# Feed-forward of a two-layer decoder trunk: one plain tile ahead of 21 seven-product tiles, instead of two ahead of 20

### What does this kernel compute?

```python
    h = rmsnorm(x, norm_ffn)
    gu = h @ w_gate_up
    x = x + (jax.nn.silu(gu[..., :D_FF]) * gu[..., D_FF:]) @ w_down
```

### What was edited?

Tile 1 of gate and up becomes the first block. The down projection still takes two plain tiles, 0 and 1; a new constant NPD = 2 stands for that, and everything that counted the down side by NSTD (act_place, stores, loads, `act_high`, `act_low`, `act_sums`, rows of `pack_weights`) counts by NPD. Tile 1, though made by a block, is stored as a plain tile. Buffers `act_t` and the banks are kept by the tile's number f = NSTD + b. In the programs of DVE (first the hunks with `plain_gate`) and ACT (then those with `units_high` and `t_high`) the order at the start is changed, and PE (last) swaps the guards of the first two blocks' banks:

```diff
-NSTD = 2
+NSTD = 1
 NBS = FT - NSTD
+NPD = 2
...
             def ffn_blocks(L):
...
-                        act_sums(L, b)
+                        if NSTD + b >= NPD:
+                            act_sums(L, NSTD + b)
...
                         plain_gate(L, 0)
                         minus_t4(L)
                         t_low(L, 0, 1)
+                        t_low(L, 1, 0)
                         plain_up(L, 0)
-                        t_low(L, 1, 0)
                         t3(L)
                         t_low(L, 2, 2)
-                        plain_gate(L, 1)
-                        plain_up(L, 1)
                         t_low(L, 3, 3)
                         ffn_blocks(L)
...
                     elif what == "ffn":
-                        units_high(L, U_FFN + 2)
                         t_high(L, 0, 1, 4)
-                        plain_silu(L, 0)
-                        units_high(L, U_FFN + 3)
-                        t_high(L, 1, 0, 0)
-                        t_high(L, 2, 2, 12)
-                        store_plain(L, 0)
                         highs_ahead(L, 0)
                         highs_ahead(L, 1)
+                        t_high(L, 1, 0, 0)
+                        plain_silu(L, 0)
                         highs_ahead(L, 2)
                         highs_ahead(L, 3)
-                        plain_silu(L, 1)
+                        t_high(L, 2, 2, 12)
                         a.wait_ge(unit_done.sem, unit_done.at(L, U_DN))
                         t_high(L, 3, 3, 8)
                         highs_ahead(L, 4)
...
                         if i == 1:
-                            if b == 0:
-                                store_plain(L, 1)
-                            else:
-                                store_block(L, b - 1)
+                            store_tile(L, NSTD + b - 1)
...
             def block_products(L, b):
-                if b == 0:
+                if b == 1:
                     fill_read(0)
-                elif b == 1:
+                elif b == 0:
                     for name in (("row", 1, 0), ("row", 1, 1)):
                         pe.wait_ge(aux_read(name), aux_read_at(L, name))
...
-                        pe.wait_ge(act_ready.sem, act_ready.at(L, NSTD))
-                        plain_acts = [act_place(f) for f in range(NSTD)]
+                        pe.wait_ge(act_ready.sem, act_ready.at(L, NPD))
+                        plain_acts = [act_place(f) for f in range(NPD)]
```

More of the change, by code:

```diff
@@ L262, in build @@
     rows_d = nc.dram_tensor("rows_spill", (MH, S + NCH), F32, kind="Internal").ap()
-    act_d = nc.dram_tensor("act_spill", (P, NSTD, S), F32, kind="Internal").ap()
+    act_d = nc.dram_tensor("act_spill", (P, NPD, S), F32, kind="Internal").ap()
     sums_d = nc.dram_tensor("act_sums_spill", (P, 2 * DPARTS, 7, HALF), F32, kind="Internal").ap()
@@ L539, in act_place @@
         def act_place(k):
-            if k < NSTD:
+            if k < NPD:
                 return part_place((M_A11, M_A12)[k], 1)
-            q, i = divmod(k - NSTD, 7)
+            q, i = divmod(k - NPD, 7)
             return part_place(i, q % 2)
@@ L1085, in act_low, with act_sums @@
                 v.tensor_tensor(lo, whole, hi.bitcast(F32), ALU.subtract).then_inc(act_ready.sem, 1)
-            def act_sums(L, b):
-                p = b // 2
+            def act_sums(L, f):
+                p, odd = divmod(f - NPD, 2)
                 t = [t_four(j) for j in range(4)]
-                f = NSTD + b
                 for h in range(2):
                     v.wait_ge(act_made.sem, act_made.at(L, 2 * f + 2))
-                if b % 2 == 0:
+                if not odd:
                     v.wait_ge(sums_stored.sem, sums_stored.at(L, 16 * p))
@@ L1342, in ffn_down @@
                         if g == 0 and i in (0, 1):
-                            act_low(L, NSTD + 5 + i)
+                            act_low(L, NPD + 5 + i)
                         if g < NDB - 2 and (i >= 4) == (g % 2 == 0):
-                            act_low(L, NSTD + 7 * (g // 2 + 1) + (i - 4 if g % 2 == 0 else i + 3))
+                            act_low(L, NPD + 7 * (g // 2 + 1) + (i - 4 if g % 2 == 0 else i + 3))
                         elif g == NDB - 2:
@@ L1602, in store_plain, with store_tile, store_acts @@
                 a.dma_start(act_d[:, f, :], act_t[:, f % 2, :, :].rearrange("p h c -> p (h c)")).then_inc(plain_stored.sem, 16)
-            def store_block(L, b):
-                store_acts(L, b)
-                if b % 2:
-                    store_sums(L, b)
-            def store_acts(L, b):
-                p = b // 2
-                a.wait_ge(act_made.sem, act_made.at(L, 2 * (NSTD + b) + 2))
-                if b % 2 == 0:
+            def store_tile(L, f):
+                if f < NPD:
+                    store_plain(L, f)
+                else:
+                    store_acts(L, f)
+                    if (f - NPD) % 2:
+                        store_sums(L, f)
+            def store_acts(L, f):
+                p, odd = divmod(f - NPD, 2)
+                a.wait_ge(act_made.sem, act_made.at(L, 2 * f + 2))
+                if not odd:
                     a.dma_start(sums_d[:, p, 0, :], act_t[:, 0, 1, :]).then_inc(even_stored.sem, 16)
@@ L1642, in act_high @@
             def act_high(L, k):
-                if k < NSTD:
-                    a.wait_ge(plain_landed.sem, plain_landed.at(L, 16 * NSTD))
+                if k < NPD:
+                    a.wait_ge(plain_landed.sem, plain_landed.at(L, 16 * NPD))
                 else:
-                    q, i = divmod(k - NSTD, 7)
+                    q, i = divmod(k - NPD, 7)
                     a.wait_ge(act_landed[i].sem, act_landed[i].at(L, 16 * q + 16))
@@ L1667, in ffn_blocks @@
                             previous_read(L, b, 0)
-                            a.activation(act_t[:, b % 2, 0, :], x_bank, ACT.Copy).then_inc(copied.sem, 1)
+                            a.activation(act_t[:, (NSTD + b) % 2, 0, :], x_bank, ACT.Copy).then_inc(copied.sem, 1)
                         if i == 2:
                             previous_read(L, b, 1)
-                            a.activation(act_t[:, b % 2, 1, :], x_bank, ACT.Copy).then_inc(copied.sem, 1)
+                            a.activation(act_t[:, (NSTD + b) % 2, 1, :], x_bank, ACT.Copy).then_inc(copied.sem, 1)
                         if i == 3:
@@ L1697, in previous_read @@
             def previous_read(L, b, h):
-                if b < 2:
-                    a.wait_ge(plain_stored.sem, plain_stored.at(L, 16 * (b + 1)))
-                elif b % 2 == 0:
-                    a.wait_ge(act_summed.sem, act_summed.at(L, 4 * (b // 2 - 1) + (1 if h == 0 else 3)))
+                f = NSTD + b - 2
+                p, odd = divmod(f - NPD, 2)
+                if 0 <= f < NPD:
+                    a.wait_ge(plain_stored.sem, plain_stored.at(L, 16 * (f + 1)))
+                elif f >= NPD and not odd:
+                    a.wait_ge(act_summed.sem, act_summed.at(L, 4 * p + (1 if h == 0 else 3)))
                     if h == 1:
-                        a.wait_ge(even_stored.sem, even_stored.at(L, 16 * (b // 2)))
-                else:
-                    a.wait_ge(act_summed.sem, act_summed.at(L, 4 * (b // 2 - 1) + (2 if h == 0 else 4)))
-                    a.wait_ge(odd_stored.sem, odd_stored.at(L, 16 * (b // 2)))
+                        a.wait_ge(even_stored.sem, even_stored.at(L, 16 * (p + 1)))
+                elif f >= NPD:
+                    a.wait_ge(act_summed.sem, act_summed.at(L, 4 * p + (2 if h == 0 else 4)))
+                    a.wait_ge(odd_stored.sem, odd_stored.at(L, 16 * (p + 1)))
             def ple_high(c, h):
@@ L1728, in ffn_down @@
             def ffn_down(L):
-                act_high(L, NSTD)
-                store_acts(L, NBS - 1)
+                act_high(L, NPD)
+                store_acts(L, FT - 1)
                 for i in (1, 2):
-                    act_high(L, NSTD + i)
+                    act_high(L, NPD + i)
                 a.wait_ge(unit_done.sem, unit_done.at(L, U_DN + 1))
@@ L1736, in ffn_down @@
                 highs_ahead(L, 7 * NBS + 3)
[L1737 removed]
+                store_sums(L, FT - 1)
                 for i in range(3, 7):
[L1739 removed]
+                    act_high(L, NPD + i)
                 a.wait_ge(unit_done.sem, unit_done.at(L, U_DN + 2))
@@ L1751, in ffn_down @@
                             if (i >= 4) == (not second):
-                                act_high(L, NSTD + 7 * (q + 1) + (i + 3 if second else i - 4))
+                                act_high(L, NPD + 7 * (q + 1) + (i + 3 if second else i - 4))
                         highs_ahead(L, k + 6)
```

28 lines of the change are left out of this document (13 added, 15 removed).

### What did one profiled run look like?

One profiled execution on the slowest core, in us unless ns is written; L12 is line 12 of the kernel. 1 busy time (PEld: TensorE's weight loads), 2 busy tenths in 40 slices (PEclk: granted clock), 3 DMA queues, 4 the chain that ended last, 5 costly groups with the idle time before them and its releaser, 6 DMA issues.

```text
span 2437.8 us, 30233 instructions
## 1 busy us (share of the span) xinstructions
PE 2414.3 (99%) x11528; PEld 1992.8 (82%) x11528; DVE 1529.6 (63%) x1955; ACT 972.3 (40%) x1428; POOL 1212.8 (50%) x768
## 2 busy tenths in 40 slices
PE   8999999999999999999999999999999999999998
PEld 6888878888888878888878887888888888888886
DVE  8967846555444467675596778546545444776745
ACT  5323334433333343446333352335333333343553
POOL 2211212278788868882122112222888788698710
PEclk9999999999999999999999999999999999999999
DMA  4342222123233255332143322312223233545211
GB/s 174 102 100 59 74 76 96 35 91 108 95 121 108 87 186 165 126 125 70 39 158 98 81 57 70 98 59 69 88 90 108 92 119 112 190 146 165 78 52 69
DMA packets 108415, 245.92 MB, mean 101 GB/s; under 512 B 35688, under 2 KB 44136, under 8 KB 104432
## 3 DMA queue, kind: packets, MB, share of 16 engines
q1 hardware_dynamic: 60880, 126.90, 17.0%
q10 hardware_dynamic: 47392, 117.09, 14.5%
HBM read 179.43 MB, written 51.41 MB: 95 GB/s over the span
## 4 chain that ended last, share of the span: by engine, by line
PE 60%; DVE 2%; ACT 1%; issue 0%; POOL 0%; ACTq 0%; DVEq 0%; POOLq 0%
PE proj L2194 9%; PE proj L2196 9%; PE proj L2195 9%; PE proj L2292 3%; PE proj L2291 3%; PE proj L2290 3%; PE proj L2258 3%; PE aux L2258 3%; PE proj L2256 3%; PE aux L2256 3%; PE aux L2257 3%; PE proj L2257 3%; PE aux L2292 2%; PE aux L2291 2%; PE aux L2290 2%; DVE h_lo L622 0%
## 5 line engine op out<-in xcount | busy, mean ns | idle before, releaser
L2146 POOL TENSOR_TENSOR w_lo<-w_raw,w_hi 128x1024 fp32r<-128x1024 f32 x98 | 255.6, 2609 | 932.0 <-ACT w_hi L1579 919.4
L2194 PE MATMUL proj<-h_hi,w_hi 128*128 128x512 f32 x1376 | 547.0, 398 | 1.4 <-POOL w_lo L2146 0.9
L2196 PE MATMUL proj<-h_lo,w_hi 128*128 128x512 f32 x1376 | 536.5, 390 | 0.0
L2195 PE MATMUL proj<-h_hi,w_lo 128*128 128x512 f32 x1376 | 536.4, 390 | 0.0
L2153 POOL TENSOR_TENSOR w_lo<-w_raw,w_hi 128x512 fp32r<-128x512 f32 x180 | 273.9, 1525 | 119.5 <-ACT w_hi L1561 119.5
L2153 POOL TENSOR_TENSOR w_lo<-turns,w_hi 128x512 fp32r<-128x512 f32 x180 | 268.6, 1494 | 89.2 <-ACT w_hi L1561 89.2
L2194 PEld LDWEIGHTS proj<-h_hi,w_hi 128*128 128x128 f32 x1376 | 258.7, 188 | 58.6 <-issue 4.8
L2195 PEld LDWEIGHTS proj<-h_hi,w_lo 128*128 128x128 f32 x1376 | 258.8, 188 | 54.3 <-issue 2.9
L2196 PEld LDWEIGHTS proj<-h_lo,w_hi 128*128 128x128 f32 x1376 | 258.6, 188 | 54.3
L1561 ACT ACTIVATE w_hi<-turns 128x512 fp32r<-128x512 f32 x180 | 113.1, 628 | 227.9 <-PE proj L2258 99.1
L1561 ACT ACTIVATE w_hi<-w_raw 128x512 fp32r<-128x512 f32 x180 | 112.3, 627 | 223.7 <-PE aux L2258 93.2
(11 more groups left out here) (330 smaller groups left out, 5330.0 us busy)
## 6 DMA issues: line engine op xcount, KB each, us to landing
w_raw<-weights SPq DMA_DIRECT2D x160, 512.0 KB, 3.5
turns<-weights SPq DMA_DIRECT2D x60, 512.0 KB, 3.8
act_sums_spill<-rows ACTq DMA_DIRECT2D x20, 1024.0 KB, 6.9
h_whole<-act_sums_spill ACTq DMA_DIRECT2D x40, 512.0 KB, 3.8
act_sums_spill<-act ACTq DMA_DIRECT2D x20, 512.0 KB, 5.2
ffn_b_whole<-act_sums_spill ACTq DMA_DIRECT2D x20, 512.0 KB, 5.0
act_sums_spill<-act ACTq DMA_DIRECT2D x20, 256.0 KB, 4.3
ffn_bw_whole<-act_sums_spill ACTq DMA_DIRECT2D x10, 512.0 KB, 4.1
```

The lines of the kernel that those rows point to most:

```text
L2146: g.tensor_tensor(wlo[:, slot, 0:n], w, whi[:, slot, 0:n].bitcast(F32), ALU.subtract).then_inc(weights_ready.sem, 1)
L2194: pe.matmul(out, wh, rhi, start=first, stop=False)
L2195: pe.matmul(out, wl, rhi, start=False, stop=False)
L2196: return pe.matmul(out, wh, rlo, start=False, stop=final)
```

### How long did it take before?

| | us |
|---|---|
| median of 3 runs (2439.28 to 2439.76) | 2439.54 |
| the profiled execution | 2439.59 |
| its span, first to last instruction | 2437.8 |
| PE busy in the span | 2414.3 (99%) |
| POOL busy | 1212.8 (50%) |
| DVE busy | 1529.6 (63%) |
| mean granted TensorE clock | 0.998 |

### What happened to the run time?

Change in run time: +0.97%.

The changed kernel takes 2463.12 us (median of 4 runs, 2462.83 to 2464.31) against 2439.65 before: slower by a ratio of 1.0097, 95% interval 1.0085 to 1.0108. The profiled execution took 2463.0, with a span of 2461.2 where it was 2437.8.

What follows compares the result with a forecast made beforehand. PE, busy for 99% of the span, was taken as the bound, so every wait it gets adds time. Per layer -2.72 saved, +10.4 stall and +3.0 slow clock, twice, gave +21.4 on 2439.6: 2461.0 us, range 2446 to 2467.

Steps and rivals of the forecast that it cites:

- Saving 2.72 a layer: PE in each layer: 84 matmuls for one tile in place of 96, 2.72 us less.
- Place and cause of the stall: Block 0, each layer: one PE gap between A12 and S2, ended by ACT's copy, which queues behind work needing t3.
- Floor 3.7: Ahead of S2 in block 0: PE waits 3.7 us even if DVE and POOL don't disturb each other.
- contention to 9.3 or 11.5: Ahead of S2: DVE and POOL steps exclude each other, making PE's wait 9.3 or 11.5 us; the middle, 10.4, was taken.
- my two manners: Before t3's end: DVE first, t3 ends 495.5, wait 9.3; or in turn or POOL first, 502.9, wait 11.5 us.
- Clock, 3.0 behind each stall: PE behind each layer's stall: slow matmuls at half clock lose 3.0 us, taken from the kernel's start.
- Rival 1: Behind block 0's stalls: the stalls come but PE's clock stays up, +15.4, 2455.0 us; chance 0.12.
- Costed at nothing: Effects given no cost, among them late units_high at the last block's end, covered by 16 PE fills, 22 us.
- the shift of 2.7 us: Last block: the odd 147 products make units_high of the two down units wait one product longer, 2.7 us.
- rival 4: Block 1 stalls as well, or the last block's end costs its 2.7 twice: 2466 to 2472 us; chance 0.06.
- POOL catches up before block 1, banks in time: After S2: POOL needs 15.60 of a block's 19.00 us and catches up; banks of blocks 0 and 1 are free in time.
- sum of +21.4: Whole kernel, both layers: saving, stall and clock loss together, 2 x (-2.72 + 10.4 + 3.0), giving 2461.0 us.

Runs made afterwards that it cites:

- e1: Changed kernel with ACT's first copy of block 0 ahead of the high parts of sums 2 and 3 in its queue; 2455.26 us.
- e5: Changed kernel with DVE's t3 ahead of plain_up of tile 0 in its queue; 2458.88 us.
- e2: Changed kernel with POOL's steps for block 0 of layer 1 cut to 32 of 512 columns, so its result is wrong; 2456.57 us.
- e6: Changed kernel with POOL's weight sums 1 and 2 of block 0 made before its first low part; 2460.76 us.
- e3_fill_gap: Changed kernel with 44 extra matmuls into an unused bank between A12 and S2 of block 0; 2461.44 us.
- e9_slots: Changed kernel with the planner's half slot for the odd number of products put ahead of block 0, not behind block 20; 2459.54 us.
- e8: Changed kernel with e1, e5, e6 and e7's end order together, DVE's queue in order of need and minus_t4 earlier; 2447.55 us.
- e10: Changed kernel with e9_slots's planner edit, e8's start of block 0 and the store of tile 0 two steps later; 2447.76 us.
- e12: e11 with POOL also waiting in block 1 for DVE's last low part of block 0 before making block 1's sums; 2448.63 us.
- e4: Changed kernel with ACT's high parts for the down units and down's first operands one to two products later in the last block; 2459.45 us.
- e7: Changed kernel, second order of ACT's last block: both plain activations' high parts also ahead of the first down unit's; 2460.91 us.
- e11: e10 with DVE reading block 0's gate bank after one of the four low parts of sum 3, not behind all; 2443.11 us.

### Why was the prediction right, and where it was not?

- **Saving 2.72 a layer.** Right: 24 matmuls less, pace elsewhere as before.
- **Place and cause of the stall.** Right: one gap in each layer between A12 and S2, ended by the copy behind t3; moving the copy (e1), t3 (e5) or POOL's work (e2, e6) each changes it as the queues say.
- **Floor 3.7, contention to 9.3 or 11.5, taken 10.4.** It was 10.1. The floor is shown by e2_short_pool, 3.62. Neither of my two manners was the one: the engines took turns for all eight steps of POOL, as in the second, but a pair of turns took 1.72 (13.77 us for eight, 481.63 to 495.40) and not the 1.9 of the two steps alone, and DVE finished alone. So t3 ended at 501.6, between 495.5 and 502.9. The middle was near by luck of these two.
- **Clock, 3.0 behind each stall.** The step is right, the size too large: 1.95 and 1.65. It was taken from the kernel's start, one sample of something that varies (below). Rival 1, no fall, is excluded by the granted clock of 0.50, the rows at 0.43 and e3_fill_gap.
- **"Costed at nothing": the last block's end.** This step failed. I had the shift of 2.7 us and named 16 fills of down units as its cover; but those fills themselves need `act_high` and `act_low` of the plain activations, which stand behind the shifted `units_high` in ACT's queue. They lost 1.3 in layer 0 and 3.7 in layer 1. It was a part of rival 4, with 0.06. e9_slots takes it away.
- **POOL catches up before block 1, banks in time.** Right: no gap in block 1 [the stretch 512 to 534 above].

The sum of +21.4 against +23.4 measured hides two misses of opposite sign: the stalls and the clock came out 3.0 lower, the last block's end 5.0 higher. So the place and the cause were right and one term of the sum was missing; that the time came within 2.1 us is luck in that part.

### What carries over to other kernels?

A tile that costs more than its rival may still be paid for what runs beneath it: before a step is moved to a stage's start, count how long each helper engine needs for its first operands against the time that is left ahead of the first use. Here 21.76 us of cover were given up for 2.72, and no tried order of the queues filled it again. A stall is placed by the order of a queue but sized by the work that is late, so undoing one place moves it to the next (e1, e8, e10, e12). And when a count changes parity, follow every round-robin slot behind it to the first consumer, through the queue of the engine that waits, not only to the product that was named.

### What did the runs show of the hardware?

**The price of a gap on PE doesn't grow with the gap.** Slow matmuls behind it (a distance of starts over 0.3 us) and their cost over 0.2267 each, all in the profiled executions:

| gap, us | slow matmuls | cost, us | runs |
|---|---|---|---|
| 10.1 | 7 to 11 | 1.5 to 2.4 | changed kernel, e2, e4, e7, e9 |
| 7.7 to 8.0 | 11 to 14 | 2.3 to 3.0 | e5, e6 |
| 6.4 | 10, 14 | 2.1, 2.9 | e1 |
| 3.6 to 4.6 | 7 to 14 | 1.5 to 3.0 | e2, e10, e12 |
| 2.0 to 2.1 | 9 or 10 | 1.7 | changed kernel, e3, e8 |
| 2.1 | 1 | 0.1 | e1, e2, e5, e6 |
| 1.7 | 1 | 0.1 | e6, e11 |

A gap of 2.0 to 2.1 us brought the lower clock in four of eight cases, and at the same place, ahead of the down units of layer 1, in two executions and not in four others; none of up to 1.7 did. So splitting one gap of 4.6 in three saved more (4.6 us of time for two layers) than the 2 x 1.2 us that the gaps shrank by. The Trainium skill, TensorE: Matmul & The Clock Gate, section "Part 1: The HAM clock gate (the 'warmup' mystery)", says that the count of slow matmuls differs between executions of one kernel and that with 512 columns they stand 426.7 ns apart; the traces agree with the distance, 0.43 us. Each kernel here has one trace, but its two layers differ alike: in e10_start_and_slots the same gap of 4.59 has 7 slow matmuls behind it in layer 0 and 14 in layer 1.

**DVE and POOL, both with work queued, took turns**, strictly so for the eight steps of POOL from 481.63 on: 1.72 us for one step of each, so DVE went on at 36% of its own pace (0.62, from 2.48 for four), while POOL, with 1.28 alone, lost a quarter. It isn't so in every stretch: at 504.94 POOL's first step took 2.63, while DVE ended three `t_low` steps at their own pace of 0.60. DVE's steps that read PSUM were spared: in e12_pool_waits L1194 took 0.68 at 505.84 while a step of POOL ran from 505.33 to 507.07. Moving POOL's work out of DVE's busiest stretch was worth 1.1 us of DVE for each step moved.
